# A hybrid state-space and pooling block on eight cores: the pooling branch is moved ahead of the first projection tiles

## The chip, the cores and the metric

The kernel runs on the 8 cores of one Trainium2 chip. Each core computes 64 of the 512 positions of the output. The metric is the device time in microseconds (us) of the slowest core, the median of several runs. PE is TensorE (PEld its weight loads), DVE is VectorE, ACT is ScalarE, POOL is GpSimd, and SP is SyncE, whose queue issues all DMAs here.

## What is computed

```python
h = rms_norm(x, norm_mix)
proj = h @ w_in                        # 2048 -> 2048
u, v = proj[..., :1024], proj[..., 1024:]
y_ssm = s5_mixer(u)                    # 64 groups of 16 channels, each drives 64 complex diagonal states;
                                       # scan over positions, Re(C s) + D u, gelu, then g * sigmoid(g @ w_glu + b)
y_pool = pool_mixer(v)                 # trailing means over 2/4/8/16 minus the token, a 256x256 map per group
x = x + concat([y_ssm, y_pool]) @ w_out
x = x + (silu(h2 @ w_gate) * (h2 @ w_up)) @ w_down    # h2 = rms_norm(x), 2048 -> 5632 -> 2048
return rms_norm(x)
```

All is float32. The state-space part needs every earlier position, so a core computes u for all 512 positions it sees; v is needed only for its own 64 positions and a halo of 16 (the near positions).

## The kernel before

The weights are cut into 169 tiles of 128 x 2048 floats (1 MB). `tile_stream` (L58) gives their order, and every core reads all of them in that order: 8 u tiles (two column halves of four row quarters each), 8 v tiles, 4 glu tiles with the pooling map behind the first, 16 tiles of the output projection (the pooling half, 8 to 15, first), then eleven blocks of gate, up and down tiles. Tiles are counted from 0. In the text u00 is tile ("u", 0, 0) and so on; the first half is u00 to u03, the second u10 to u13.

**Slots.** A tile is loaded by SP into one of 19 slots of 8 KB a partition (`raw_at`, L156). Three slots are free from the start, of which one is lent to `xg` (the near columns of the normed input); the others lie where H_hi and H_lo (the input split into two fp32r parts), xs, the tables and the state-space buffers lie, and come free only as these die: ten after the u tiles, the last six after the last output product of the states ("C", 3). `load` (L420) waits, in queue order, for the last use of the slot (`wait_tile`, L388), and the tiles behind it in the queue wait too.

**u tiles.** ACT copies a tile to `w_hi` in fp32r (`hi`, L469), DVE or, for tiles 1, 2 and 4, POOL writes the rest in place (`lo`, L729 and L791), and PE does three products (hi hi, lo hi, hi lo) for each of 4 row tiles and 4 position blocks: 48 matmuls (L1343 to L1345). The input is split in the same way (`x_hi` on ACT, `x_lo` on DVE, L797). ACT squares the 16 row tiles of x (L490), POOL adds the squares (L740), and PE sums them over partitions (`rstd`). Four buffers `sqb` hold squares not yet added.

**Tables.** DVE works out the parameters of the states (L823 to L965), then the powers of lambda, seven steps with the table of round 0 beside them (`powers_and_table`, `last_of_table`, L885 to L911), in small operations of which each waits for the one before (`settle`). POOL makes the output products of C (L690), and later the tables of rounds 1 to 3 (`lam_table`), each when the table before has been transposed by PE ("lamTr", "lamTi").

**State-space rounds.** Four rounds of 8 pairs of groups. Small PE jobs are placed by hand between the matmuls of the tiles (`place`, L328, by tile and step): the transposed tables, "ut" (u transposed), "bu", "Z" and "C". DVE does rot, front, own and y of each round (L985 to L1080), ACT evacuates and does gelu. The banks 4, 5 and 6, 7 of PSUM go round among these jobs by turns (freeB, freeC). Rounds 2 and 3 need the second half of u.

**The end.** After ("C", 3) come the gelu of round 3, glu, the output projection, the residual, and the feed-forward tiles, for which the input is held and each weight tile is used once.

Of the kernel before, what the change touches and what calls it, by code (L numbers as in the profile page):

```python
# [91 lines left out]
def plan_slots(offers, wanted, once=(), lent={}):  # L92

    free, slots, before = [], [None] * TILES, [None] * TILES
    for n in range(TILES):
        free = list(offers.get(n, ())) + free
        if wanted(n):  # L100
            slots[n] = s = free.pop(0)
            before[n] = max((m for m in range(n) if slots[m] == s), default=None)
            if s not in once and lent.get(n) != s:
                free.append(s)
    return slots, before


U_DONE = AT["v", 0, 0]
V_DONE = AT["glu", 0, 0]
SSM_DONE = AT["glu", 0, 1]  # L110

RAW_FRONT, RAW_XG, RAW_AFTER_SSM = (0, 1), 2, (7, 8, 9, 16, 17, 18)
EARLY_IN_XG, LATE_IN_XG = 2, V_DONE + 12
RAW_AFTER = {4: 4, 10: 4, 5: 5, 11: 5, 6: 6, 12: 6, 13: 6, 14: 7, 15: 7, 3: 7}
RAW_OFFERS = {0: RAW_FRONT, EARLY_IN_XG: (RAW_XG,), U_DONE - 1: tuple(RAW_AFTER), LATE_IN_XG: (RAW_XG,),
              LATE_IN_XG + 2: RAW_AFTER_SSM}
RAW_SLOT, RAW_BEFORE = plan_slots(RAW_OFFERS, lambda n: True, (), {EARLY_IN_XG: RAW_XG})  # L120

HI_SLOT, HI_BEFORE = plan_slots({0: (0, 1)}, split)
# [1403 lines left out]
```

## Time and profile before

| what | us |
|---|---|
| median of 3 runs | 687.37 (687.29 to 696.49) |
| the profiled execution, its own time | 687.77 |
| its span (first to last instruction, core 3, the slowest) | 686.2 |
| spans of the eight cores | 675.9 to 686.2 |
| busy: PE, DVE, POOL, ACT | 480.6, 197.5, 138.4, 77.5 |
| moved by DMA | 185.97 MB, mean 271 GB/s |

The profile is one execution, 1.6 us longer by its own time than by its span and 0.4 us above the median. Busy time counts work that ran, so an engine that waits shows as idle.

### The profile page before, as it was taken

The page shows a single profiled execution, that of the slowest core. Times are in us where ns is not written, and L with a number is a line of the kernel's source. Part 1 is how long each engine was busy: PE and PEld are TensorE (multiplying, and loading weights), DVE is VectorE, ACT ScalarE, POOL GpSimd, SP SyncE. Part 2 cuts the span into 40 slices and gives each one's busy share as a digit, 9 for nine tenths or more (in the row PEclk, how much of TensorE's full clock was granted, in tenths as well). Part 3 has the DMA queues.
Part 4 walks back from the last instruction along what each step waited for, and adds up shares of the span by engine and source line. Part 5 has one row for each costly group of instructions (what it writes and reads, how often), then busy time and mean ns, then how long its engine had stood idle before and what let it go on. Part 6 is the DMA issues. An engine that isn't in the chain of part 4 may idle for free.

```text
span 686.2 us, 8082 instructions; the slowest of 8 cores (675.9 to 686.2 us)
## 1 busy us (share of the span) xinstructions
PE 480.6 (70%) x3080; PEld 284.4 (41%) x3080; DVE 197.5 (29%) x355; ACT 77.5 (11%) x124; POOL 138.4 (20%) x151
## 2 busy tenths in 40 slices
PE   1980869989998998667565666666665656666563
PEld 1870657867553634442333333242423233232321
DVE  4898987798388202000000000000000000000001
ACT  4560140211310201100000000000000000000002
POOL 0594739798850000000000000000000000000000
PEclk9995786999999999999999999999999999999998
DMA  8902010446996999999999999999999999999981
GB/s 250 329 26 82 11 62 1 184 123 182 273 332 191 288 327 335 351 350 343 317 347 343 346 342 326 344 344 347 343 340 339 333 347 342 340 336 341 344 298 42
DMA packets 26117, 185.97 MB, mean 271 GB/s; under 512 B 2912, under 2 KB 2912, under 8 KB 3936
## 3 DMA queue, kind: packets, MB, share of 16 engines
q1 hardware_dynamic: 26080, 185.46, 80.9%
q8 instruction: 25, 0.41, 0.2%
q14 instruction: 12, 0.10, 0.1%
HBM read 184.93 MB, written 0.52 MB: 270 GB/s over the span
## 4 chain that ended last, share of the span: by engine, by line
SPq 54%; DVE 13%; DMA 12%; PE 11%; issue 5%; POOL 4%; ACT 1%; DVEq 0%; POOLq 0%; ACTq 0%
SPq L432 53%; DMA raw<-weights 10%; PE ps L1356 2%; PE ps L1343 2%; PE ps L1266 2%; DMA xs<-xT 2%; POOL lam L663 1%; PE ps L1344 1%; PE ps L1345 1%; DVE lam_tmp_dve L652 1%; POOL lam L651 1%; DVE par L784 1%; DVE ZZ L780 1%; DVE par L780 1%; DVE par L789 1%
## 5 line engine op out<-in xcount | busy, mean ns | idle before, releaser
L1223 PE MATMUL ps<-raw,H 128*64 128x256 f32 x1408 | 171.4, 384 | 101.4 <-DMA raw<-weights 101.4
L1223 PEld LDWEIGHTS ps<-raw,H 128*64 128x64 f32 x1408 | 111.0, 136 | 164.7 <-issue 141.8
L1223 PE MATMUL ps<-raw,F 128*64 128x512 f32 x352 | 86.4, 609 | 46.4 <-DMA raw<-weights 46.4
L1147 DVE SCALAR_TENSOR_TENSOR fr<-ps,fin,sl 128x256 f32<-128x256 f32 x11 | 5.3, 483 | 377.1 <-PE ps L1223 377.1
L765 POOL TENSOR_TENSOR gres<-res_row,gfin 128x512 f32<-128x512 f32 x1 | 1.3, 1272 | 477.4 <-DVE res_row L1204 477.4
L1343 PE MATMUL ps<-w_hi,H_hi 128*128 128x512 f32 x128 | 56.2, 439 | 35.5 <-DVE w_lo L794 20.0
L1223 PEld LDWEIGHTS ps<-raw,F 128*64 128x64 f32 x352 | 25.3, 137 | 96.0 <-issue 96.0
L1344 PE MATMUL ps<-w_lo,H_hi 128*128 128x512 f32 x128 | 53.8, 420 | 0.0
L1345 PE MATMUL ps<-w_hi,H_lo 128*128 128x512 f32 x128 | 53.4, 417 | 0.0
L1343 PEld LDWEIGHTS ps<-w_hi,H_hi 128*128 128x128 f32 x128 | 26.1, 204 | 42.4 <-issue 36.5
L1356 PE MATMUL ps<-raw,xg 128*80 128x512 f32 x64 | 31.6, 623 | 0.0
L1345 PEld LDWEIGHTS ps<-w_hi,H_lo 128*128 128x128 f32 x128 | 26.3, 206 | 6.1
L1344 PEld LDWEIGHTS ps<-w_lo,H_hi 128*128 128x128 f32 x128 | 26.3, 206 | 4.7
L579 ACT COPY F<-ps 128x256 f32<-128x256 f32 x11 | 4.1, 372 | 201.2 <-PE ps L1230 201.2
L663 POOL TENSOR_TENSOR lam<-lam,lam_tmp_pool 128x512 f32<-128x512 f32 (+5 forms) x24 | 24.1, 1004 | 3.4
L572 ACT ACTIVATE sl<-ps,fin 128x256 f32<-128x256 f32 x11 | 5.2, 474 | 171.7 <-PE ps L1223 171.7
L1266 PEld LDWEIGHTS ps<-u_ownT,bb 32*128 32x128 f32 x128 | 17.6, 209 | 10.8 <-issue 10.8
L740 POOL TENSOR_TENSOR sqsum<-sqsum,sqb 128x512 f32<-128x512 f32 x15 | 21.3, 1419 | 1.9
L652 POOL TENSOR_TENSOR lam_tmp_pool<-lam,powers_signed 128x512 f32<-128x512 f32 (+5 forms) x24 | 21.1, 881 | 0.0
L1266 PE MATMUL ps<-u_ownT,bb 32*128 32x64 f32 x128 | 19.9, 300 | 0.8 <-ACT u_ownT L532 0.8
L651 POOL TENSOR_TENSOR lam<-lam,powers 128x512 f32<-128x512 f32 (+5 forms) x24 | 19.3, 806 | 3.4
L732 POOL TENSOR_TENSOR w_lo<-raw,w_hi 128x2048 fp32r<-128x2048 f32 x3 | 14.2, 4736 | 24.6 <-ACT w_hi L474 24.4
(175 smaller groups left out, 443.5 us busy)
## 6 DMA issues: line engine op xcount, KB each, us to landing
raw<-weights SPq DMA_DIRECT2D x169, 1024.0 KB, 33.5
xs<-xT SPq DMA_DIRECT2D x3, 1024.0 KB, 18.4
bb<-blocks SPq DMA_DIRECT2D x1, 1536.0 KB, 27.5
xs<-xT SPq DMA_DIRECT2D x2, 512.0 KB, 10.8
c_in<-c_in SPq DMA_DIRECT2D x1, 512.0 KB, 4.0
x_rows<-x_own SPq DMA_DIRECT2D x1, 512.0 KB, 14.4
gfin<-norm_final SPq DMA_DIRECT2D x2, 256.0 KB, 15.3
out_rows<-res_row SPq DMA_DIRECT2D x2, 256.0 KB, 2.2
```

Of the source, the lines that this page charges most:

```text
L432: sp.dma_start(raw[RAW_SLOT[n]][:, :], weights[n]).then_inc(raw_full[RAW_SLOT[n]], 16)
L651: step(eng.tensor_tensor(dst, lam[:, :, ks, src], one_bc(lp, i, 0, r, n)[:, :, ks, :], mult))
L652: step(eng.tensor_tensor(t, lam[:, ::-1, ks, src], power_bc(lps, i, r, n)[:, :, ks, :], mult))
L663: last = eng.tensor_tensor(dst, dst, t, add)
L732: nc.gpsimd.tensor_tensor(w_lo[RAW_SLOT[n]][:, :], raw[RAW_SLOT[n]][:, :], w_hi[HI_SLOT[n]][:, :].bitcast(f32), sub).then_inc(lo_pool, 1)
L740: nc.gpsimd.tensor_tensor(sqsum[:, :], sqsum[:, :], sqb[k % len(sqb)][:, :], add).then_inc(sq_added, 1)
L1223: ins = mm(ps[OWN * h:OWN * h + OWN, bank, at_:at_ + n], stationary, moving[:, n * h:n * h + n], start=first, stop=last)
L1266: ins = mm(ps[:, 6 + c, OWN * k:OWN * k + OWN], bb[rows, o + P * n:o + P * n + P], u_ownT[rows, n, :], start=True, stop=True)
L1343: mm(o, H_hi[:, kt, ts_], hi[:, cols], start=kt == 0, stop=False)
L1344: mm(o, H_hi[:, kt, ts_], lo[:, cols], start=False, stop=False)
L1345: ins = mm(o, H_lo[:, kt, ts_], hi[:, cols], start=False, stop=kt == KT - 1)
L1356: ins = mm(ps[0:VT, a, :], xg[:, kt, :], raw[RAW_SLOT[n]][:, NW * s:NW * s + NW], start=kt == 0, stop=kt == KT - 1)
```

## The change

The new order of tiles is: 8 v tiles, u00, the pooling map, u01, output tiles 8, 9, 10, u02, output tiles 11 to 15, u03, the second half of u, 4 glu tiles, output tiles 0 to 7, then the feed-forward part as before.

```diff
-    t = [("u", half, kq) for half in range(2) for kq in range(4)]
-    t += [("v", half, kq) for half in range(2) for kq in range(4)]
-    t += [("glu", 0, 0), ("pool", 0, 0), ("glu", 1, 0)] + [("glu", half, 1) for half in range(2)]
-    t += [("out", kt, 0) for kt in (*range(8, 16), *range(8))]
+    t = [("v", half, kq) for half in range(2) for kq in range(4)]
+    t += [("u", 0, 0), ("pool", 0, 0), ("u", 0, 1)] + [("out", kt, 0) for kt in (8, 9, 10)]
+    t += [("u", 0, 2)] + [("out", kt, 0) for kt in range(11, 16)] + [("u", 0, 3)]
+    t += [("u", 1, kq) for kq in range(4)]
+    t += [("glu", half, kq) for kq in range(2) for half in range(2)]
+    t += [("out", kt, 0) for kt in range(8)]
```

**Slots.** There are 20, written out by hand. xs now lies where H_lo is written (`x_lo` writes over the x it reads), which frees three more slots at the start (six in all). Slots 3, 4, 16 to 19 wait for ("C", 3), slot 5 for the last gelu; the first tile that waits so is tile 40 of the stream, counted from 0 (it was tile 30).

```diff
+OLD, H_SLOTS, HI_SLOTS, SSM_SLOTS = (0, 1, 2), range(6, 14), (14, 15), (3, 4, 16, 17, 18, 19, 5)
+RAW_SLOT = [0, 1, 2, 3, 4, 5, 0, 1, 2, 3, 4, 5, 0, 1, 2, 3, 4, 5, 0, 1, 3,
+            2, 0, 1, 6, 10, 2, 7, 11, 0, 8, 12, 1, 6, 9, 13, 14, 15, 10, 2, *SSM_SLOTS]
```

**The order on SP's queue.** The constants, the near columns of x as an input of their own (0.66 MB), tiles 0 to 5, c_in, 6, x quarter 0, 7, 8, 9, x quarter 1, 10, 11, 12, x quarter 2, 13, 14, then

```diff
+            wait_aux(sp, ("jpool", 0))
+            sp.wait_ge(cf_rdy, 2)
+            sp.dma_start(bb[:, :], blocks).then_inc(bb_full, 16)
+            load(15)
+            load(16)
             load_x(3)
+            load(17)
+            sp.dma_start(res_row[:, :, :], x_own).then_inc(xo_full, 16)
+            for n in range(18, TILES):
                 load(n)
```

**DVE.** It scales the near columns first (`xg`), does the near sums, and then all parameters, all seven power steps, round 0's table and the last powers before the first `lo` of u00. All `lo` are DVE's.

```diff
+            nc.vector.tensor_tensor(xg[:, :, :], xn[:, :, :], gain.unsqueeze(2).to_broadcast([P, KT, VT]), mult) \
+                .then_inc(xg_rdy, 1)
             parameters_step()
+            near_sums()
+            parameters_until_phase()
+            near_mean_square()
+            parameters_after_phase(near_root)
+            powers_and_table(0, 6)
+            last_of_table()
+            last_powers()
...
+            x_lo(4, 8)
+            lo(U_TILES[1])
+            small_dve("pmx", 0)
             phase_table(nc.vector, step, settle, ph_tmp[0], 0, 2 * RK)
             dve.wait_ge(ph_rdy, 1)
+            x_lo(8, 12)
+            lo(U_TILES[2])
+            x_lo(12, 16)
+            lo(U_TILES[3])
+            small_dve("part", 0)
```

`near_mean_square` waits for a PE job "vr" placed behind tile 1. `x_lo` now waits for the square of its row tile too. "part" adds the pooling half of the output projection (banks 4, 5) to the residual. Later on DVE: lo(u12), own 0, lo(u13), rot 1, front 1, own 1, y 0, y 1, skip 1, rot 2 and so on.

**POOL.** It no longer does any `lo`. The order of adding squares around the tables:

```diff
             output_products(nc.gpsimd, step, settle)
+            nc.gpsimd.memset(cft[:, 0, 0:1], 0.0).then_inc(c_folded, 1)
+            add_squares(1, 4)
+            wait_tile(gp, NEAR_DONE)
+            output_blocks(nc.gpsimd, gp, step, settle)
+            add_squares(4, 12)
             gp.wait_ge(powers_rdy, 1)
             for r in range(1, ROUNDS):
                 wait_aux(gp, ("lamTi", r - 1))
                 lam_table(nc.gpsimd, step, settle, lam_tmp[1], r)
                 if r == 1:
+                    add_squares(12, KT)
```

**ACT.** There are three `sqb` buffers, so a square waits until the third before it has been added. The order, cut:

```diff
+            x_parts(0)      # x_hi of a quarter, then its four squares
...
+            small_act("lamTr", 0)
+            small_act("lamTi", 0)
+            x_parts(2)
+            hi(U_TILES[2])
+            x_parts(3)
+            hi(U_TILES[3])
...
+            small_act("lamTr", 2)
+            small_act("gelu", 0)
+            small_act("lamTi", 2)
+            small_act("u", 1)
+            small_act("ut", 1)
+            small_act("gelu", 1)
```

**PE.** The small jobs are placed anew: "pmat" behind step 3 of u00, "jpool" and round 0's tables in u01, "rstd" in u03; rounds 0 and 1 in u10 and u11 as before; "lamTr" 2 at step 13 of u12; C 0, "lamTi" 2 in u13, and behind u13's last step C 1, ut 1, bu 2 and Z 2; behind the second glu tile "lamTr" 3, "lamTi" 3, bu 3, Z 3, C 2 and C 3, the order of which is

```diff
+        place(24, 15, ("C", 1), ("ut", 1))
+        place_bu(2, (24, 15), (24, 15), (24, 15), (24, 15))
+        place(24, 15, ("Z", 2))
+        place(26, 3, ("lamTr", 3), ("lamTi", 3))
+        place_bu(3, (26, 3), (26, 3), (26, 3), (26, 3))
+        place(26, 3, ("Z", 3), ("C", 2), ("C", 3))
```

## Rows read from the trace of the kernel before

**Rows 1.** The page, the span in 40 slices of 17.2 us.

```profile
DMA  8902010446996999999999999999999999999981
GB/s 250 329 26 82 11 62 1 184 123 182 273 332 191 288 327 335 351 350 343 317 347 343 346 342 326 344 344 347 343 340 339 333 347 342 340 336 341 344 298 42
```

**Rows 2.** Windows, all engines: stretch, busy times, PEclk, DMA share, GB/s.

```profile
300.00:640.00 340.00, 215.33 (x1468) 114.21 (x1466) 4.35 (x9) 7.62 (x18) 0.00 (x0) 0.99 1.00 341
640.00:674.60 34.60, 22.65 (x132) 9.64 (x128) 0.48 (x1) 0.85 (x2) 0.00 (x0) 1.00 0.78 270
674.60:686.20 11.60, 2.51 (x12) 1.09 (x12) 3.08 (x9) 3.65 (x7) 1.27 (x1) 0.79 0.12 45
0.00:34.00 34.00, 19.85 (x77) 16.24 (x78) 22.84 (x51) 16.62 (x25) 9.55 (x8) 1.00 0.93 289
```

**Rows 3.** Waits of SP's queue up to 230 us: total, times, longest.

```profile
SPq L390 <- PE ps L1345: 124.6, 6, 30.1
SPq L450 <- DVE H_lo L800: 34.2, 1, 34.2
```

**Rows 4.** Timeline, start and length: ("C", 3) on PE and y 3 on DVE.

```profile
226.07 0.69 PE L1288 MATMUL ps<-SS,cf 128*32 128x64 f32 x32
...
226.96 0.29 DVE L1079 TENSOR_TENSOR y_sb<-ps,du 128x128 f32<-128x128 f32 x1 [1.30 <-PE ps L1288]
```

**Rows 5.** Waits of PE up to 230 us, the longest.

```profile
PE ps L1343 <- DVE w_lo L794: 20.0, 1, 20.0
```

**Rows 6.** DVE groups with POOL idle (28.5 to 34.7 us).

```profile
L789 DVE SCALAR_TENSOR_TENSOR par<-par 128x32 f32<-128x32 f32 x5 | 0.9, 189 | 0.2
```

**Rows 7.** DVE groups with POOL busy (43.5 to 58.5 us).

```profile
L784 DVE TENSOR_SCALAR par<-par 128x32 f32<-128x32 f32 x2 | 2.6, 1285 | 0.2
```

**Rows 8.** Windows of DVE alone: stretch, busy (count), PEclk, DMA.

```profile
58.70:66.70 8.00, 7.01 (x34) 0.50 0.34 105
85.00:90.10 5.10, 4.79 (x14) 0.73 0.00 0
```

**Rows 9.** Windows of PE alone: stretch, busy (count), PEclk, DMA share, GB/s.

```profile
20.00:38.00 18.00, 18.00 (x81) 1.00 0.86 285
71.00:76.50 5.50, 5.49 (x14) 0.50 0.00 0
104.00:117.00 13.00, 13.00 (x63) 0.52 0.01 2
```

**Rows 10.** Windows of the v products (L1356) on PE.

```profile
203.40:211.30 7.90, 7.90 (x18) 1.00 0.76 232
```

**Rows 11.** PE groups from 227 to 290 us: the pooling half's output tiles.

```profile
L1223 PE MATMUL ps<-raw,pmx 128*64 128x512 f32 x64 | 15.0, 622 | 0.0
```

**Rows 12.** Windows of POOL alone: the tables of rounds 2 and 3.

```profile
127.70:154.60 26.90, 24.55 (x28) 1.00 0.43 144
169.30:187.70 18.40, 16.11 (x29) 1.00 0.90 268
```

**Rows 13.** ACT groups of the whole span.

```profile
L474 ACT CAST w_hi<-raw 128x2048 fp32r<-128x2048 f32 x7 | 13.3, 1905 | 30.8 <-DMA raw<-weights 19.6 <-PE ps L1345 11.2
L490 ACT ACTIVATE sqb<-xs 128x512 f32<-128x512 f32 x15 | 8.8, 628 | 6.9 <-POOL sqsum L740 6.9
L536 ACT ACT_TABLE_LOAD x1 | 1.3, 1283 | 0.0
```

**Rows 14.** Timeline: u10 begins; lo(u12); y 0 behind own 1; last part of bu 2.

```profile
91.84 0.78 PE L1343 MATMUL ps<-w_hi,H_hi 128*128 128x512 f32 x1
...
130.69 2.29 DVE L794 TENSOR_TENSOR w_lo<-raw,w_hi 128x2048 fp32r<-128x2048 f32 x1 [2.38 <-ACT w_hi L474]
...
170.12 0.29 DVE L1079 TENSOR_TENSOR y_sb<-ps,du 128x128 f32<-128x128 f32 x1 [0.17 <-DVE SS L1064]
...
181.54 1.10 PE L1266 MATMUL ps<-u_ownT,bb 32*128 32x64 f32 x8
```

**Rows 15.** POOL groups up to 94 us: the adding of squares.

```profile
L740 POOL TENSOR_TENSOR sqsum<-sqsum,sqb 128x512 f32<-128x512 f32 x15 | 21.3, 1419 | 1.9
```

More of the change, by code:

```diff
@@ L89, in slot8, with emit @@
     return k // 8 * 8 + k % 4 * 2 + k % 8 // 4
[L92 to L122, printed above, removed]
+U_TILES = [n for n in range(TILES) if split(n)]
+NEAR_DONE = AT["v", 1, 3]
+LAST_FRONT = AT["u", 0, 3]
+GLU = AT["glu", 0, 0]
+OLD, H_SLOTS, HI_SLOTS, SSM_SLOTS = (0, 1, 2), range(6, 14), (14, 15), (3, 4, 16, 17, 18, 19, 5)
+RAW_SLOT = [0, 1, 2, 3, 4, 5, 0, 1, 2, 3, 4, 5, 0, 1, 2, 3, 4, 5, 0, 1, 3,
+            2, 0, 1, 6, 10, 2, 7, 11, 0, 8, 12, 1, 6, 9, 13, 14, 15, 10, 2, *SSM_SLOTS]
+SLOTS = 20
+RAW_SLOT += [RAW_SLOT[-SLOTS + k % SLOTS] for k in range(TILES - len(RAW_SLOT))]
+RAW_BEFORE = [max((m for m in range(n) if RAW_SLOT[m] == RAW_SLOT[n]), default=None) for n in range(TILES)]
+FIRST_SSM = RAW_SLOT.index(16)
+HI_SLOT = {n: k % 2 for k, n in enumerate(U_TILES)}
+HI_BEFORE = {n: U_TILES[k - 2] if k > 1 else None for k, n in enumerate(U_TILES)}
 HI_COUNT = [sum(split(m) for m in range(n + 1)) for n in range(TILES)]
 RAW_USE = [RAW_SLOT[:n + 1].count(RAW_SLOT[n]) for n in range(TILES)]
-def lo_by_pool(n):
-    return n in (1, 2, 4)
-def emit(nc, xT, x_own, weights, small, blocks, c_raw_in, norm_final, out):
+def emit(nc, xT, x_near, x_own, weights, small, blocks, c_raw_in, norm_final, out):
     f32, f32r, i32 = mybir.dt.float32, mybir.dt.float32r, mybir.dt.int32
@@ L368, in emit @@
         turn = {}
-        for kinds in (("Z", "C", "jglu", "jres"), ("rstd", "lamTr", "lamTi", "ut", "bu", "rms")):
+        for first, kinds in ((1, ("Z", "C", "jglu", "jres")),
+                             (0, ("vr", "pmat", "jpool", "rstd", "lamTr", "lamTi", "ut", "bu", "rms"))):
             for n, j in enumerate(j for j in aux_order if j[0] in kinds):
-                turn[j] = n
+                turn[j] = first + n
         LAST_C = ("C", ROUNDS - 1)
@@ L601, in _ @@
[L601 to L623 removed]
+            small_act("near sq", 0)
@@ new lines, in _ @@
+            small_act("trig", 0)
+            small_act("near root", 0)
+            small_act("v", 0)
+            x_parts(0)
+            act.wait_ge(raw_full[RAW_SLOT[U_TILES[0]]], 16 * RAW_USE[U_TILES[0]])
+            for k in range(4):
+                first_hi(k)
+            small_act("v", 1)
+            x_parts(1)
+            small_act("pl", 0)
+            hi(U_TILES[1])
+            small_act("pm", 0)
+            small_act("lamTr", 0)
+            small_act("lamTi", 0)
+            x_parts(2)
@@ L626, in _ @@
+            small_act("gelu", 1)
+            small_act("lamTr", 3)
+            small_act("lamTi", 3)
+            small_act("gelu", 2)
+            small_act("gelu", 3)
+            small_act("gl", 0)
+            small_act("sg", 0)
+            small_act("rsq", 0)
+            small_act("rsq", 1)
+            small_act("root2", 0)
+            for i in range(FB):
+                small_act("silu", i)
+                small_act("F", i)
             for b in range(2):
```

418 lines of the change are left out of this document (205 added, 213 removed).

## The prediction, made before the changed kernel was run

> **What bounds the kernel now.** I read the strip of the span first. From 171 us to 675 us the DMA engines are busy nearly throughout at 330 to 350 GB/s, while the eleven slices ahead of that hold gaps [rows 1]. All 169 weight tiles (177 MB) have to be streamed once, so the end is set by when the stream becomes unbroken and how many bytes are left then. The reader should see in the windows that the stream moves 341 GB/s from 300 to 640 us, thins to 270 over the last 34.6 us before the last landing, and that 11.6 us of work follow it [rows 2]. Ahead of it SP's queue is what waits: 124.6 us for the u products to free slots and 34.2 us for H_lo [rows 3]. The tile that waits for the last output product, ("C", 3), is tile 30; that product ends at 226.76 and y 3, which frees its bank, at 227.25 us [rows 4]. I call this moment LC. From LC to the end of the span it takes 459 us, with 139 tiles to issue.
>
> **The end rule for the changed kernel.** There the queue stands before tile 40. All tiles before it can land ahead of LC (below), so 129 tiles and the final gain are left: 129 x 1.0486 + 0.52 = 135.8 MB. The thin last stretch carries 34.6 us x 270 GB/s = 9.3 MB; the other 126.5 MB at 341 GB/s take 371 us; with some 2.8 us to start the idle stream again and 11.6 us of tail the span ends at LC + 371 + 34.6 + 2.8 + 11.6 = LC + 420 [rows 2]. PE doesn't starve the stream: behind LC it needs some 30 us up to the first gate tile, and seven slots are given at LC, two by glu and eight by the output tiles within them, 17 tiles or over 50 us of stream. So ten tiles more are ahead, worth 459 - 420 = 39 us, and the change gains only if LC moves by less than 39 us. It comes out even at LC = 266.
>
> **The front, step by step.** Times are from the span's start.
>
> *The v tiles hide.* They are loaded at once at 289 GB/s, 3.6 us each [rows 2]; the near columns have landed at about 7.4 us. On PE 18 v records took 7.9 us, so a tile of 8 is 3.5 us [rows 10], the first at the half clock more. v ends near 45 us, and tile 1 near 21.5, which holds "vr" and with it DVE's `near_mean_square` some 3 us.
>
> *DVE's chain does not hide.* Nothing of u can begin before DVE has done all parameters and powers. Before, that cost one wait of PE, 20.0 us for the `lo` of u03 [rows 5], since three u tiles had gone ahead of it. An operation with its `settle` takes 0.19 us and 0.1 us of gap with POOL idle [rows 6]: xg 1.5, the first exponential 3.8, near sums 1.5, up to the phase 3.8, the wait for "vr" and its operations 4, second exponential 3.9, root 1.4, the rest 4.9. That is 32.5 us, and POOL's output products start there. With POOL at work the same small operations take 1.29 us [rows 7]: 13.6 us went by for what is 4.9 us alone, a factor of 2.8. Power steps 0 to 3 with their table cost 8.0 us alone, less some for two x_lo among them, so 7.1 [rows 8]; POOL's products, three squares and the blocks fill 20 us beside them, so they take 7.1 x 2.8 = 20, to 52.5. Steps 4 and 5 (2.4 and 3.2 alone) meet four more squares: 7.5. Step 6 takes 5.1 [rows 8], the last powers 1.6: 66.7. A quarter of `lo` and x_lo 0: u00 starts at 68.8 (before: 14.2). Bounds: wholly unstretched 53, every step stretched 75.
>
> *u00 to u02.* 81 matmuls took 18.0 us at full clock, so a tile of 48 is 10.7 [rows 9]. After its 20 us of idling PE ran the first 14 in 5.5 us at granted 0.50, 2.7 us more than at full clock [rows 9]; here it idles as long. u00 with 2.7 and pmat 2.0 ends at 84.2; the pooling map 2.0; u01 with jpool 0.65 and two tables 2.1 at 99.6; three output tiles at 1.9 (64 records in 15.0 us are eight tiles [rows 11]) at 105.2. lamTi 0 is done at 95.6, and ACT does x_parts(2) only behind it: copies, four x_hi, four squares at 0.63 and `hi` 1.9 [rows 13] end at 104.1, `lo` at 106.7. So PE waits 1.5 us; u02 ends at 117.4, the five output tiles at 126.8.
>
> *The hold before u03.* x_square(15) needs square 12 added, and POOL adds 12 only behind round 1's table. Squares 8 to 11 are added by 106 (1.42 us each [rows 15]). A table took 26.9 us beside a busy DVE and 18.4 beside an idle one [rows 12]; DVE has little to do here, so I take 20: 126. Then one addition 1.4, the square 0.6, `hi` 1.9, `lo` 2.6: u03 starts at 132.5, a wait of 5.7, and ends at 144.7 with rstd 1.5. Its cover is gone because POOL's work moved, not because there is more. The roots and the mean are done beside u03; memset and the first u row 1.2: u10 starts at S = 145.9. Before it was 91.8 [rows 14].
>
> **u10 to LC.** u10: 10.7, slow u rows 1.5, ut 1.1, bu 4.4, Z 2.1, S + 19.8. u11: 10.7, tables 2.1, bu 4.4, Z 2.1, S + 39. POOL's table 2 starts when lamTi 1 is out, S + 26, and takes 24 to 26.9: u12 meets it at step 13 (S + 48.4), waits 2 us and ends at S + 53. u13 with C 0 and lamTi 2: S + 65.4. DVE's piece from lo(u12) to y 0 lasted 130.69 to 170.12 us, 39.4 us [rows 14]; it starts at S + 29, since `hi` of u12 stands behind lamTi 1 on ACT, and ends at S + 68.4. A wait is added here: ACT does gelu 0 ahead of lamTi 2 and the u rows, and gelu 0 waits for y 0. Behind it: table load 1.3 [rows 13], gelu 0.55, lamTi 1.2, four more u rows, ut 1.1 on PE: bu 2 ends at S + 80.2. From there to LC it was 182.64 to 227.25, 44.6 us [rows 4, 14], with the same DVE steps in the same order. Sum: LC = S + 125 = 271 (before: u10's start + 135.4). DMA: tiles 33 to 37 are issued when u13 is done, 38 and 39 behind the two glu tiles at S + 84 to 88, so all have landed some 25 us before LC.
>
> **The sum.** LC = 271, the span 691. That is 4.8 us more than the 686.2 of the profiled execution; its own time stands 1.6 us over its span and 0.4 over the median of 687.37. So 687.4 + 4.8 = 692 us.
>
> A rule that speaks against the change: beside the rows [rows 9] in which PE ran at 0.50 after idling, and again 13 us at 0.52 from 104 us on, some 15 us after a gap of 5 us, the Trainium skill (TensorE: Matmul & The Clock Gate, Part 1: The HAM clock gate) says that the clock falls when PE has idled and comes back only after it has been kept busy. By that rule the 5.7 us before u03 can cost a spell at half clock as well.
>
> **The rivals.**
>
> *DVE isn't stretched (faster).* For it: POOL's seven products and three squares are only 12 us of work, and DVE could slip between them. Against: over 15 us such operations went at 1.29 us [rows 7]. u00 starts at 53, 16 us earlier, and all behind it too, 676; if the squares also come round in time before u03, 5.7 less, 670. Faster by over 2% (measured here, 2% or 13.7 us is about what can be told from no change) needs LC at 252.
>
> *POOL paces both halves (slower).* The tables take the 26.9 us of round 2 throughout [rows 12]: 6.9 more before u03, and from u10 to LC the 135.4 us of before instead of 125, since lamTr 2 and 3 and DVE's front and own steps are all held by it. 692 + 6.9 + 10.4 = 709. It decides from the point at which table 1 runs beside lo and x_lo. For it: two of three tables were long. Against: DVE has gaps before u03.
>
> *Half clock (slower).* 13 us at half clock do 6.5 us of work [rows 9]. Such a spell in u03 and another in u10 or u11 cost 13: 705.
>
> *The stream is not what the end hangs on (slower).* If the ten tiles ahead don't come off the end, 731 = LC + 459 and 1.6. Against: 1.00 of DMA busy over 340 us [rows 2].
>
> **How the numbers follow.** Forecast 0.58; DVE not stretched 0.17; POOL paces 0.15; half clock 0.07; stream 0.03. So faster by over 2% 0.17, slower by over 2% 0.25, within 0.58. The range 674 to 708 leaves out the lower half of the first rival and the upper ends of the others.
>
> **What the profile of the changed kernel would show.** PE's first u matmul at 66 to 71 us (53 would make the first rival right). DVE's par and powers operations at 1.1 to 1.3 us from 32 to 52 us. A wait of `hi` or `lo` of u03 that ends with a POOL addition, 4 to 8 us. The last L1288 group at 266 to 276 us, an idle DMA stretch of 20 to 30 us right before, and then a stream with no gap that lasts 405 to 412 us. The forecast is wrong if LC is under 252 or over 281, or if the stretch behind LC is not within 5 us of 420.

## The result, and the profile after

The changed kernel takes 705.92 us, median of 4 runs (704.05 to 706.75); the kernel before took 687.33 in the same comparison. The ratio is 1.028, 95% interval 1.0239 to 1.032: slower by 2.8%. The prediction said 692, no change. That was not so; 705.9 still lies in its range of 674 to 708, near the upper end and at the number of its half-clock rival. The profiled execution took 705.1 us with a span of 703.5 (core 0; the other cores 695.9 to 703.5). Beside experiments 1 to 4 the kernel before scattered from 685.7 to 707.3 us, so these four are read by their traces more than by their times; beside the others its median was 685.3 to 686.9.

First the strip, to be read beside [rows 1]; PEclk is the granted clock in tenths, a slice is 17.6 us.

```profile
PEclk9985898899898585588888999999999999999997
DMA  8994187700558530799999999999999999999991
GB/s 257 333 342 172 37 252 250 234 5 11 170 191 295 174 120 0 218 331 339 342 347 336 342 326 352 338 338 342 336 337 346 335 346 334 347 341 334 339 343 79
```

The stream is unbroken from slice 17 on, some 284 us; before it was from 227. Ahead of it slice 16 is empty: the queue stands before tile 40. PEclk is lowest in slices 4, 14, 16 and 17, and slices 7 and 8 (u02 and u03), 11 and 13 aren't full either; the forecast had allowed for a low clock behind the first wait alone.

Timeline of the end of the chain, to be read beside [rows 4]:

```profile
282.10 1.11 PE L1330 MATMUL ps<-SS,cf 128*32 128x64 f32 x32 [11.08 <-DVE SS L1081]
283.42 0.29 DVE L1096 TENSOR_TENSOR y_sb<-ps,du 128x128 f32<-128x128 f32 x1 [1.57 <-PE ps L1330]
283.79 1.47 SPq L413 DMA_DIRECT2D raw<-weights  x3
```

LC, the moment at which y 3 gives back the bank of C 3, is 283.7 us instead of 227.25, and 0.1 us later the queue issues. Windows, columns as in [rows 2]:

```profile
109.70:115.70 6.00, 5.98 (x15) 4.70 (x16) 2.65 (x3) 4.12 (x7) 5.00 (x12) 0.52 0.98 322
136.00:139.20 3.20, 3.04 (x7) 2.51 (x8) 2.21 (x2) 1.91 (x1) 0.00 (x0) 0.50 1.01 317
187.00:193.00 6.00, 6.00 (x27) 4.23 (x26) 5.79 (x6) 0.00 (x0) 5.57 (x5) 0.51 0.01 4
232.30:244.20 11.90, 11.45 (x98) 10.76 (x100) 4.41 (x7) 0.00 (x0) 10.32 (x20) 0.50 0.50 160
255.00:284.00 29.00, 9.76 (x149) 8.82 (x147) 24.02 (x42) 0.50 (x2) 0.00 (x0) 0.57 0.01 1
283.70:703.50 419.80, 292.95 (x1898) 152.20 (x1898) 13.53 (x33) 19.97 (x40) 1.27 (x1) 0.94 0.96 325
```

From LC to the end it takes 419.8 us (it was 459), with 29 us of idle DMA right before. So the ten tiles ahead came off the end as worked out, 39 us; but LC moved by 56.5, and 17 us were lost. Waits of PE up to 290 us, beside [rows 5]:

```profile
PE ps L1385 <- DVE H_lo L806: 26.6, 1, 26.6
PE ps L1385 <- DVE w_lo L799: 8.3, 2, 4.6
PE ps L1330 <- DVE y_sb L1096: 4.7, 1, 4.7
```

The first is the front, and u00 starts at 69.0. The second is two waits for low parts, 4.6 us ahead of u02 and 3.65 ahead of u03. The third is new: C 1 waits for own 1, and last for y 0, which stands right behind own 1 on DVE and empties the bank of C 0; bu 2 is queued behind C 1.

### The profile page after: what moved, and what is told of

The parts are those of the page before. It is cut to its first block, busy times and chain, and to the rows that moved or that the text cites. A ratio compares the mean times of both kernels' runs of the same rounds, so it can differ in the third digit from the quotient of the medians.

```text
span 703.5 us, 8119 instructions; the slowest of 8 cores (695.9 to 703.5 us)
## 1 busy us (share of the span) xinstructions
PE 497.9 (71%) x3080; PEld 296.8 (42%) x3080; DVE 189.5 (27%) x365; ACT 78.6 (11%) x126; POOL 116.8 (17%) x149
## 4 chain that ended last, share of the span: by engine, by line
SPq 40%; PE 24%; DVE 16%; DMA 12%; issue 4%; ACT 3%; DVEq 0%; ACTq 0%
SPq L413 39%; DMA raw<-weights 12%; PE ps L1263 7%; PE ps L1385 4%; PE ps L1387 3%; PE ps L1386 3%; PE ps L1308 2%; DVE powers L786 2%; DVE hT L786 2%; DVE ZZ L786 1%; PE ps L1396 1%; DVE ZZ L1072 1%; DVE lam L663 1%; DVE hA L786 1%; DVE ZT L786 1%
## 5 line engine op out<-in xcount | busy, mean ns | idle before, releaser
L1263 PE MATMUL ps<-raw,H 128*64 128x256 f32 x1408 | 174.7, 396 | 72.8 <-DMA raw<-weights 72.8
L1263 PEld LDWEIGHTS ps<-raw,H 128*64 128x64 f32 x1408 | 111.8, 141 | 138.3 <-issue 105.1
L1263 PE MATMUL ps<-raw,F 128*64 128x512 f32 x352 | 88.5, 627 | 39.3 <-DMA raw<-weights 39.1
L675 POOL TENSOR_TENSOR lam<-lam,lam_tmp_pool 128x512 f32<-128x512 f32 (+5 forms) x24 | 26.0, 1083 | 3.4
L1308 PE MATMUL ps<-u_ownT,bb 32*128 32x64 f32 x128 | 23.4, 338 | 3.5 <-ACT lamT L525 1.5
L1308 PEld LDWEIGHTS ps<-u_ownT,bb 32*128 32x128 f32 x128 | 21.1, 246 | 7.9 <-issue 7.9
L1396 PEld LDWEIGHTS ps<-raw,xg 128*80 128x80 f32 x64 | 10.0, 161 | 30.8 <-issue 30.8
L799 DVE TENSOR_TENSOR w_lo<-raw,w_hi 128x2048 fp32r<-128x2048 f32 x7 | 16.1, 2295 | 24.3 <-ACT w_hi L463 24.3
L806 DVE SCALAR_TENSOR_TENSOR H_lo<-xs,consts,H_hi 128x512 fp32r<-128x512 f32 x16 | 16.0, 1052 | 17.9 <-ACT sqb L479 17.7
```

The lines of the kernel that those rows point to most:

```text
L675: last = eng.tensor_tensor(dst, dst, t, add)
L799: nc.vector.tensor_tensor(w_lo[RAW_SLOT[n]][:, :], raw[RAW_SLOT[n]][:, :], w_hi[HI_SLOT[n]][:, :].bitcast(f32), sub).then_inc(lo_dve, 1)
L806: nc.vector.scalar_tensor_tensor(out=H_lo[:, k, :], in0=xs[:, k, :], scalar=gain[:, k:k + 1], in1=H_hi[:, k, :].bitcast(f32), op0=mult, op ...
L1263: ins = mm(ps[OWN * h:OWN * h + OWN, bank, at_:at_ + n], stationary, moving[:, n * h:n * h + n], start=first, stop=last)
L1308: ins = mm(ps[:, 6 + c, OWN * k:OWN * k + OWN], bb[rows, o + P * n:o + P * n + P], u_ownT[rows, n, :], start=True, stop=True)
L1396: ins = mm(ps[0:VT, 4 + a, :], xg[:, kt, :], raw[RAW_SLOT[n]][:, NW * s:NW * s + NW], start=kt == 0, stop=kt == KT - 1)
```

## The experiments

Where I read a run by its trace I take the end of the last C product, "C 3" in the table (0.5 us ahead of LC as defined), since that is found in the same way in all cores; where a text below says by how much y 3 moved, it is this end; the eight cores of one execution give eight readings. Figures: median of the eight, lowest to highest.

| kernel | u00 starts | C 3 ends | from there to the end | time |
|---|---|---|---|---|
| before | 14.1 | 226.6 (224.1 to 229.1) | 455.1 (451.1 to 459.4) | 687.3 |
| after | 68.7 | 281.6 (277.8 to 283.9) | 418.7 (416.6 to 422.1) | 705.9 |
| GpSimd after the powers | 54.3 | 271.9 (270.0 to 285.0) | 419.8 (417.5 to 422.2) | 705.4 |
| gelu 0 later | 68.5 | 277.0 (275.7 to 281.0) | 420.8 (418.0 to 423.4) | 703.4 |
| squares early | 68.9 | 274.3 (271.1 to 279.8) | 418.0 (416.5 to 420.1) | 699.8 |
| additions before table 1 | 68.8 | 282.5 (280.2 to 286.3) | 420.7 (417.4 to 425.2) | 710.6 |
| tile 20 early | 68.8 | 276.9 (275.9 to 278.9) | 419.1 (416.7 to 423.1) | 701.4 |
| waits filled | 68.5 | 274.3 (273.7 to 276.9) | 418.5 (416.9 to 421.8) | 700.8 |
| y 3 held | 68.5 | 297.1 (296.7 to 298.6) | 420.2 (418.7 to 422.5) | 722.0 (one run) |
| together | 55.1 | 266.1 (262.8 to 270.3) | 416.4 (414.6 to 421.0) | 690.3 |
| phase table later | 55.0 | 257.1 (255.6 to 263.8) | 418.0 (414.6 to 421.3) | 682.2 |
| the same, waits filled | 55.1 | 255.1 (254.0 to 264.0) | 416.4 (414.3 to 421.3) | 682.0 |
| phase table last | 54.8 | 261.4 (260.9 to 264.7) | 418.4 (416.2 to 421.5) | 686.1 |
| factor early | 55.4 | 254.8 (252.6 to 256.2) | 419.4 (416.2 to 421.9) | 677.8 |

**1. GpSimd waits for the powers.** Square 3 gets a buffer of its own, since c_in is read later.

```diff
+            gp.wait_ge(powers_rdy, 1)
             gp.wait_ge(factor_rdy, 1)
             gp.wait_ge(c_full, 16)
             output_products(nc.gpsimd, step, settle)
```

> Undoes one part of the cost of the front: POOL begins its products only after DVE's parameter chain has stored its powers. Theory A (POOL's products and additions stretch the DVE chain, in the trace of after it ends at 66.7 us): the chain ends near 50, u00 starts at 52 to 54 instead of 69.0, all that follows comes 12 to 16 us earlier, the last C products and y 3 near 268 to 272 instead of 283.7, and by the rule that the span ends 420 us behind y 3 the time is 690 to 694. Theory B (the chain is as long without POOL): u00 starts at 69 or later, and the time is 706 or more. Theory C (the later tiles and the squares of x hold the u tiles instead): u00 starts at 52 to 54, but u02 or u03 gives it back, and the time is 698 to 706.

DVE groups from 32 to 40 us, two of after, then one of this kernel:

```profile
L786 DVE TENSOR_TENSOR powers<-powers 128x128 f32<-128x128 f32 x2 | 2.5, 1242 | 0.2
L664 DVE TENSOR_TENSOR lam_tmp_dve<-lam,powers_signed 128x32 f32<-128x32 f32 x1 | 0.2, 181 | 0.0
```

```profile
L790 DVE TENSOR_TENSOR powers<-powers 128x128 f32<-128x128 f32 x4 | 1.2, 292 | 0.4
```

The same multiplication takes 292 ns alone and 1242 beside GpSimd, 950 more. One operation of GpSimd in after, from 31 to 45 us, lasts about as long:

```profile
L711 POOL TENSOR_TENSOR cfo<-cfo,cft 128x512 f32<-128x512 f32 x1 | 1.3, 1264 | 0.1
```

So an operation of VectorE that is held loses most of one operation of GpSimd's. Not every one is held: the second row, in the same window of after, took 181 ns. From 31.4 to 48.9 us GpSimd began 13 operations of over 0.5 us, and 14 of VectorE's 27 took 0.6 to 1.4 us, the other 13 their 0.18 to 0.29. So the number held is near GpSimd's count and half of VectorE's, and the 1.29 us each that the prediction took from [rows 7] holds for about every second operation. The Trainium skill (SBUF — State Buffer, SBUF: two separate sides) says that a VectorE operation with two SBUF inputs and a GpSimd operation that reads SBUF exclude each other for the whole instruction. The 950 ns more beside one of 1264 agree with that.

The chain ends at 50.8 instead of 66.7 us and u00 starts at 54.3: the stretching is shown, 14.4 us of it at u00. It isn't all kept. ScalarE's timeline of this kernel:

```profile
67.03 0.63 ACT L482 ACTIVATE sqb<-xs 128x512 f32<-128x512 f32 x1 [1.12 <-POOL sqsum L749]
72.61 0.63 ACT L482 ACTIVATE sqb<-xs 128x512 f32<-128x512 f32 x1 [4.94 <-POOL sqsum L749]
73.14 0.57 ACT L548 COPY PL<-ps 128x512 f32<-128x512 f32 x1
```

The squares of x's second quarter now wait for additions behind GpSimd's products and blocks, and the pooling copy PL waits behind them, so PE idles 3.6 us ahead of the pooling map. C 3 comes 9.7 us earlier. Cores 6 and 7 of this execution ran at granted 0.85 over their span, and their C 3 ended at 285.0 and 281.5; the other six lie at 270.0 to 275.3. The time (696.4 to 713.7, median 705.4) hangs on those two and decides nothing by itself; by the trace theory C holds, with a gain of 10 of 14 us.

**2. gelu 0 behind ut 1 on ScalarE.**

```diff
-            small_act("gelu", 0)
             small_act("lamTi", 2)
             small_act("u", 1)
             small_act("ut", 1)
+            small_act("gelu", 0)
```

> ScalarE does gelu 0 behind lamTi 2, u 1 and ut 1 instead of ahead of them. Theory A (the gelu, with its table load, stands ahead of the copies that bu 2 waits for, 1.6 us, and what follows hangs on bu 2): bu 2 starts at 229 to 231 instead of 232.3, y 3 comes 1.5 to 4 us earlier, and the time is 702 to 704. Theory B (bu 2 is held by something else, or y 3 hangs on gelu 0): y 3 stays within 1 us of 283.7, and the time is 705 to 707.

In after, with its releasers:

```profile
225.96 1.28 ACT L536 ACT_TABLE_LOAD   x1 [17.32 <-DVE y_sb L1096]
227.47 1.05 ACT L525 COPY lamT<-ps 128x512 f32<-128x512 f32 x2
228.41 0.68 ACT L501 ACTIVATE U_own<-ps,rtok 64x512 f32<-64x512 f32 x1
232.27 1.08 PE L1308 MATMUL ps<-u_ownT,bb 32*128 32x64 f32 x4 [1.10 <-ACT u_ownT L532]
```

ScalarE stood 17.3 us for y 0 with lamTi 2 and the rows behind it. Without that (core 0) U_own is copied at 221.0, and bu 2 starts at 226.7, 5.5 us earlier. C 3 is 4.6 earlier by the medians, of which 1.0 was there at u10's start already, where the edit does nothing. Theory A, in size at the upper end of its range.

**3. The squares of x's third quarter ahead of pm and the tables' copies.**

```diff
+            x_parts(2)
             small_act("pm", 0)
             small_act("lamTr", 0)
             small_act("lamTi", 0)
-            x_parts(2)
             hi(U_TILES[2])
```

> ScalarE does the high parts and squares of x's third quarter ahead of pm, lamTr 0 and lamTi 0 instead of behind them. Theory A (PE's 4.6 us wait ahead of u02 is for this quarter's parts on ScalarE and then VectorE, and the half clock in u02 is what follows that wait): u02 starts at 105.5 to 107 instead of 109.7, no stretch at half clock behind it, ScalarE is free for u03's high parts, y 3 is 5 to 9 us earlier, the time is 697 to 701. Theory B (out 8 to 10 and u03's tile 20 hold the row of tiles whatever ScalarE does): u02 starts earlier, but u03 still starts at 135 to 137, since its tile lands at 131.5, and the time stays at 704 to 706.

u02 starts at 106.5, 1.4 us behind out 10, and from 107 to 114 us PE runs at granted 1.00. y 3 is 7.3 us earlier, the time 699.8: theory A. But the wait ahead of u03 is 5.4 us now, and the timeline says for what:

```profile
119.61 7.20 SPq L413 DMA_DIRECT2D raw<-weights  x4
121.94 0.63 ACT L479 ACTIVATE sqb<-xs 128x512 f32<-128x512 f32 x1 [6.03 <-POOL sqsum L746]
127.19 1.90 ACT L463 CAST w_hi<-raw 128x2048 fp32r<-128x2048 f32 x1 [4.63 <-DMA raw<-weights]
131.74 0.77 PE L1385 MATMUL ps<-w_hi,H_hi 128*128 128x512 f32 x1 [5.36 <-DVE w_lo L799]
```

Square 15 is done at 122.6; the high part of u03's tile starts when the tile lands, 4.6 us later. Both theories got a part: y 3 is as early as A has it, the hold of u03 is B's (median wait 3.7 us, 3.5 in after).

**4. All additions ahead of table 1.**

```diff
-            add_squares(4, 12)
+            add_squares(4, KT)
```

> GpSimd adds all squares ahead of table 1 instead of the last four behind it. By the prediction's step (square 15 waits for addition 12 behind the table, and u03 for square 15) u03 starts 3 to 5 us earlier than 136.2, and the time is 701 to 703. By the rival that the trace of after speaks for (u03's own tile 20 was issued at 125.6 and landed at 131.5, and the split of it ended at 135.9) u03 starts within 0.5 us of 136.2, and the time is 705 to 707, or a few us more if table 1 then ends late for Z 1.

Squares and additions are done by 120.8 us (core 2), and u03 still waits:

```profile
132.60 1.90 ACT L463 CAST w_hi<-raw 128x2048 fp32r<-128x2048 f32 x1 [16.17 <-DMA raw<-weights]
137.37 0.77 PE L1383 MATMUL ps<-w_hi,H_hi 128*128 128x512 f32 x1 [4.98 <-DVE w_lo L797]
```

The median over the cores is 4.6 us of wait and a start at 136.5 (after: 3.5 and 135.9). ScalarE had stood 16.2 us for the tile. The prediction's cause for this wait falls. C 3 moves by 0.9 us; the time was 704.7 to 719.8.

**5. Tile 20 early.**

```diff
-            for n in range(18, TILES):
+            for n in (20, 18, 19, *range(21, TILES)):
                 load(n)
```

with slots 0, 1, 3 for tiles 20, 18, 19 (were 3, 0, 1).

> u03's tile 20 goes into a buffer that out 9 gives back (free at 102), and is issued ahead of tiles 18 and 19, instead of into one that out 11 gives back (free at 125.6). Nothing else is changed. Theory A (the landing of tile 20 at 131.5 was what u03's high and low parts waited for; behind it comes square 15, which ScalarE ends at 129.7 and which stands ahead of them): tile 20 lands before 118, u03 starts at 133 to 134.5 instead of 136.2, and the time is 1.5 to 4 us less than that of the changed kernel on this chip. Theory B (the landing did not matter): u03 stays at 136 and the time with it. Tile 19, which out 15 needs at 130.7, now comes last; if it lands later than that, out 15 waits and the gain is lost.

The tile landed at 114.4 (core 2) instead of 131.5 (core 0 of after), and the next in line shows in the timeline:

```profile
125.87 7.67 POOL L746 TENSOR_TENSOR sqsum<-sqsum,sqb 128x512 f32<-128x512 f32 x4
127.23 0.63 ACT L479 ACTIVATE sqb<-xs 128x512 f32<-128x512 f32 x1 [16.93 <-POOL sqsum L746]
127.77 1.88 ACT L463 CAST w_hi<-raw 128x2048 fp32r<-128x2048 f32 x1
132.64 0.47 PE L1385 MATMUL ps<-w_hi,H_hi 128*128 128x512 f32 x1 [2.36 <-DVE w_lo L799]
```

With the landing out of the way it is the addition behind table 1 that holds square 15 and with it the high part. In core 0 of after the two causes lay 1.8 us apart, and the landing was the later; it was so in all eight cores, by 0.4 to 2.5 us. The wait is 1.4 us (median; 3.5 in after) and u03 starts at 134.4 (135.9), since in some cores out 15 now waits for its tile 19. C 3 is 4.7 us earlier, more than the 1.5 that u03's start gained: u03 took 12.1 us and not 14.4 and u10 20.0 and not 21.5 (medians), so the shorter wait had less half clock behind it. Theory A, a little more than its range.

**6. The waits filled with work that nobody reads.** 18 and 14 products ahead of u02 and u03, and 32, 12 and 6 transposes ahead of C 1, ut 1 and bu 2:

```diff
+                if n == U_TILES[2]:
+                    wait_emptied(pe, ("lamTi", 0))
+                    fill(18, 6, True)
+                elif n == U_TILES[3]:
+                    fill(14, 6, True)
```

> TensorE does work whose result nobody reads in its waits: 18 products of 128x128 by 128x512 ahead of u02, 14 ahead of u03, and 32, 12 and 6 transposes of 128x128 ahead of C 1, ut 1 and bu 2. No wait of another engine changes. Theory A (the half clock behind each wait is what the wait itself costs): u02 runs 10.7 us instead of 13.9, u03 about 11.5 instead of 14.6, bu 2 and Z 2 about 6.5 us instead of 11.8; y 3 comes 7 to 12 us earlier, and the time is 694 to 699. Theory B (the clock falls for other reasons, the waits only coincide with it): the spells at half clock stay, and the time is 704 to 708. Theory C (the added work costs power and brings more spells elsewhere): u02 is at full clock but u10 to u13 lose what it gained.

Windows of this kernel, core 6:

```profile
109.70:115.70 6.00, 5.72 (x26) 4.60 (x25) 0.94 (x2) 3.85 (x7) 4.71 (x14) 1.00 0.96 313
187.00:193.00 6.00, 6.00 (x29) 4.96 (x28) 4.39 (x3) 1.91 (x1) 5.57 (x5) 1.00 0.31 113
225.00:236.00 11.00, 10.53 (x109) 9.32 (x109) 5.44 (x7) 0.50 (x2) 10.09 (x13) 0.69 1.00 317
```

The first and third stretch stood at 0.52 and 0.50 in after. The second stood at 0.51 there in core 0 alone and at 1.00 in the other seven cores, so it says little. u02 starts at 109.2 as in after (109.4), so none of its parts came sooner, and it takes 11.1 us instead of 13.9; u03 takes 12.1 instead of 14.4 and bu 2 5.8 instead of 8.2 (4.8 to 7.3 by core). C 3 is 7.3 us earlier. The time is 700.8, 1.8 above theory A's range; its ratio to before, 1.0229 (1.0196 to 1.0262), overlaps that of the changed kernel, so the traces decide here and not the time. Theory A for u02, u03 and in part bu 2: the half clock is a cost of the wait, paid behind it. This agrees with the rule of the Trainium skill that the prediction named (TensorE: Matmul & The Clock Gate, Part 1: The HAM clock gate).

**7. y 3 held.** 250 transposes that nobody reads ahead of C 3.

> The changed kernel with 250 transposes of 128x128 that nobody reads ahead of C 3 on TensorE (0.134 us each, 33.5 us, of which 11 lie in the wait for the states that is there already). Theory A (the end follows y 3 by 417 to 422 us, since from y 3 on the stream never stops): y 3 comes 20 to 24 us later and the span ends 20 to 24 us later, at 720 to 727, with the stretch behind y 3 unchanged. Theory B (the stretch behind y 3 has slack, in TensorE's work or in the DMA queues): the stretch behind y 3 gets shorter than 412 us, and the time is 706 to 718.

```profile
268.31 28.98 PE L1371 MATMUL ps<-consts 128*128 128x128 f32 x250
297.23 0.69 PE L1330 MATMUL ps<-SS,cf 128*32 128x64 f32 x32
```

They took 0.116 us each, so C 3 moved by 15.5 us and not by 20 to 24. The cores' spans moved by 17.0 (medians), and the stretch behind was 420.2 (418.7 in after). Theory A, with its shift mis-sized. The profiled execution took 722.0 and the only other run 740.4, so this rests on the eight cores of one execution.

**8. Together.** Edits 1, 2, 3 and 5, with the waits that they had shown taken out: GpSimd adds squares 1 to 7 ahead of its products and all others ahead of table 1, x's fourth quarter is loaded behind tile 13, ScalarE makes u02's high part ahead of squares 9 to 11, ut 1 stands ahead of C 1.

> The edits that the readings ask for, together: GpSimd starts behind VectorE's powers, adds squares 1 to 7 first, then does its products and blocks, then adds 8 to 15, then table 1; ScalarE does the parts of x in the order in which they land, pm, the tables' copies between them, and gelu 0 behind ut 1; x's fourth quarter is loaded behind tile 13, tile 20 early; ut 1 stands ahead of C 1 on TensorE. Worked out from the trace of after: u00 starts at 54.7, u01 ends at 85 to 88, out 8 to 10 at 91 to 93, u02 at 102 to 104, out 11 to 15 at 111 to 113, u03 at 122 to 124, u10 starts at 124 to 127 (152.4 in after), y 3 at 246 to 256, and the time is 668 to 678, under that of the kernel before on the same chip. Rival (the waits move instead of going: each step is held by the next piece of VectorE or ScalarE): u10 starts at 132 to 142, and the time is 680 to 692.

The time is 690.3, ratio to before 1.0074 (1.0054 to 1.0094); u10 starts at 138.8 (core 6). u02, which was to end at 102 to 104, starts at 101.9, behind a wait of 7.4 us. DVE's timeline:

```profile
96.53 2.83 DVE L812 SCALAR_TENSOR_TENSOR H_lo<-xs,consts,H_hi 128x512 fp32r<-128x512 f32 x4 [0.24 <-DVE ph L704]
99.29 2.38 DVE L805 TENSOR_TENSOR w_lo<-raw,w_hi 128x2048 fp32r<-128x2048 f32 x1
```

The low parts stand behind the phase table, which took 19.7 us (76.6 to 96.3) beside GpSimd's blocks, additions and the start of table 1. The rival holds in time (680 to 692) and in kind: a wait moved, to a piece of VectorE.

**9. The phase table behind u03's low parts.**

```diff
-            phase_table(nc.vector, step, settle, ph_tmp[0], 0, 2 * RK)
-            dve.wait_ge(ph_rdy, 1)
             x_lo(8, 12)
             lo(U_TILES[2])
             x_lo(12, 16)
             lo(U_TILES[3])
+            phase_table(nc.vector, step, settle, ph_tmp[0], 0, 2 * RK)
+            dve.wait_ge(ph_rdy, 1)
```

> The kernel with the edits together, with one more: VectorE makes its phase table behind u03's low parts instead of ahead of x's third quarter, and ScalarE empties lamTr 0 ahead of square 11. Theory A (in the kernel with the edits together the phase table, 76.8 to 96.3 beside GpSimd's additions, stands ahead of the low parts that u02 waits for, 7.4 us): u02 starts at 93 to 96 instead of 101.9, u10 at 125 to 130 instead of 138.8, y 3 is 8 to 13 us earlier, and the time is 676 to 682, 1 to 1.5% under the kernel before. Theory B (the next wait, of out 15's tile 19 behind out 11, or of u03's parts, takes the place): u10 starts at 132 to 137, and the time is 683 to 688.

682.2 us, ratio 0.9919 (0.9888 to 0.9949). PE goes from out 10 to u02 and from out 15 to u03 with no wait, as theory A has it (u02 at 91.4, median). The phase table takes 16.0 to 17.2 us by core, over half of it beside table 1 (10.1 us where GpSimd is idle, in after), and the wait ahead of u10, 1.65 us in after, is longer, here in core 1 (6.6 us in core 3):

```profile
PE ps L1392 <- ACT U L504: 4.7, 1, 4.7
```

So something of B was there too: u10 started at 129 to 131, and the time lies at the upper end of A's range.

**10. The same with the waits behind u13 filled.**

> The kernel with the later phase table, with transposes of 128x128 that nobody reads in TensorE's waits behind u13: 6 ahead of ut 1, 8 ahead of bu 2, 8 ahead of lamTi 3, 9 ahead of bu 3, 50 ahead of C 2, 70 ahead of C 3. Theory A (the half clock there follows the waits): bu 2 goes from 7.3 to about 5 us, bu 3 from 6.7 to about 5, y 3 comes 3 to 6 us earlier and the time is 3 to 6 us less than without the fill. Theory B (this work is too light to bring the clock back, or its waits are too short to matter): bu 2 and bu 3 stay at 6.5 to 7.5 us, and the time stays within 1.5 us of that without it.

682.0 against 682.2 us: no gain, though bu 2 takes 4.8 to 6.3 us in six of eight cores, where it took 7.3 to 8.2 in all of them. Theory A was right about the clock in those six cores and wrong about the time. Of the gain little arrives: in core 5 bu 3 starts at 224.1 with the fill and 224.5 without, and C 3 is 2 us earlier by the medians (255.1 and 257.1). The two cores in which bu 2 stayed at 8.2 are also the last, with C 3 at 263.7 and 264.0 as in the latest core without the fill (263.8), and the slowest core is the time. So this run does not show what the fill would give if it worked in every core.

**11. The phase table behind u10's low parts too, and u10's tile issued ahead of out 15's.**

> The kernel with the later phase table, with that table behind u10's low parts as well, and with u10's tile issued ahead of out 15's. Theory A (in the kernel with the later table 6.6 us of TensorE's wait ahead of u10 are VectorE's phase table, 104.4 to 121.5 beside GpSimd's table 1, which stands ahead of u10's low parts): u10 starts at 123 to 126 instead of 129.8, y 3 is 4 to 7 us earlier, at 249 to 253 in most cores, and the time is 3 to 7 us less, 675 to 679 on a chip on which the kernel before takes 686 to 687. Theory B (the end of the row of tiles hangs by now on GpSimd's tables 2 and 3 or on the rows' factor): y 3 stays within 2 us, and the time at 680 to 683.

A miss: 686.1 us, 4 us more, ratio 0.9994 (0.9973 to 1.0016), and neither theory gave a loss. DVE's and ScalarE's timelines:

```profile
128.37 0.16 DVE L997 TENSOR_SCALAR vtok<-ps 128x4 f32<-128x4 f32 x1 [0.17 <-DVE ph L705]
...
130.49 0.48 DVE L1213 MEMSET U<- 64x512 f32 x1 [0.30 <-DVE rtok L827]
```

```profile
131.07 1.85 ACT L504 ACTIVATE U<-ps,rtok 128x512 f32<-128x512 f32 x3 [2.24 <-DVE U L1213]
```

The tokens' factor stands behind the table in DVE's order, U's rows need the factor, and u10 needs the rows' banks. u10 starts 5.9 us behind u03, where it was 5.6 in experiment 9, so the table's place gained nothing. The loss came from elsewhere. The second half of the edit shows in PE's waits (core 6):

```profile
PE ps L1270 <- DMA raw<-weights: 2.5, 1, 2.5
```

Out 15 waited 2.0 to 3.2 us for its tile in all eight cores (none to 2.3 in experiment 9), and u03 started 1.6 us later. Behind it u10 and u11 took 24.0 and 23.1 us instead of 21.9 and 20.1, of which u12 gave 3.2 back (medians); why they were slower is not shown. The row of experiment 9 had said as much: u10's wait ended with U's rows and not with its low parts, and I had read it as the table's place ahead of the low parts.

**12. The factor early, the table in DVE's idle time.**

```diff
-        place(20, 9, ("rstd", 0))
+        place(14, 15, ("rstd", 0))
...
             nc.vector.memset(U[0:OWN, U_INDEX[3], :], 0.0).then_inc(u_cleared, 1)
+            phase_table(nc.vector, step, settle, ph_tmp[0], 0, 2 * RK)
```

> The kernel with the later phase table (u10 at 128.9 to 130.9, time 682.2), with the tokens' factor summed and its root taken behind u02 (the squares are all added at 92.7) instead of in u03, and the phase table behind the clearing of U, in VectorE's idle time from 126 on. In the kernel with the table last, the factor stood behind the table and U's rows behind the factor, so that u10 started 5.9 us behind u03. Theory A (u03's rows then go out as soon as u03 ends): the wait ahead of u10 falls from 6.6 to 1.7 us, u10 starts at 123 to 128, y 3 lies at 250 to 257, and the time is 3 to 6 us under that of the kernel with the later table, 676 to 680 where the kernel before takes 686 to 687. Theory B (the phase table, now at 126 to 137, holds u11's low parts and round 0 instead): u11's tile waits for its low parts from u10's end on, y 3 stays at 255 to 261, and the time is 681 to 686.

```profile
124.46 0.48 DVE L1211 MEMSET U<- 64x512 f32 x1 [5.41 <-PE ps L1394]
```

```profile
PE ps L1392 <- ACT U L504: 1.6, 1, 1.6
```

U is cleared as soon as u03 ends, PE's wait ahead of u10 is 1.65 us, u10 starts at 125.9 (core 3; 127.1 by the median, 3.0 earlier than in experiment 9). 677.8 us (677.1 to 680.2), ratio 0.9882 (0.9859 to 0.9905): 1.2% faster than the kernel before, with the new order of tiles kept. Theory A. The gain is that of all edits together; the order of tiles alone, with the front as it was in the changed kernel, lost.

## Why the prediction was right and where it was wrong

The forecast of no change failed, and by its own sign: it was to be wrong with LC over 281, and LC is 283.7. The end rule and the front held, the part between them did not. Of what the profile was to show, the first u product (69.0, said 66 to 71), the idle stretch of the DMAs (29 us, said 20 to 30) and the stream (283.8 to 691.9, 408 us, said 405 to 412) came true; the last C product (282.1, said 266 to 276) and u03's wait (3.65 us and ended by a landing, said 4 to 8 and ended by an addition) did not. That the time lies in the range is owed to the range's width.

**The end rule** held in size and in kind. 420 was worked out, 419.8 measured in the profiled core; over the changed kernel and the 12 of the experiments, C 3 lying at 253 to 299 us, the stretch was 414 to 425 in every core, and when only y 3 was moved the end moved with it. Ten tiles are worth 36 us by the cores' medians (455.1 - 418.7), 39 by the slowest. The break-even was put at LC 266; in the table C 3 at 261.4 gives the time of before, at 266.1 it is 0.7% slower, at 257.1 0.8% faster, so it lies at LC 262 by the cores' medians.

**The front** held step by step: DVE's chain to 66.7 (66.7), u00 at 69.0 (68.8) and ending at 84.5 (84.2), u01 at 99.8 (99.6), out 10 at 105.1 (105.2). Experiment 1 shows the cause: GpSimd's work, not DVE's own. The factor of 2.8 was right for the chain, though not as a price of each operation. The rival of an unstretched DVE is excluded for this kernel.

**u02** was the first step to fail. The prediction gave it a wait of 1.5 us and full clock. The wait was 4.6, since the four x_lo took 6.7 us beside GpSimd's additions, which I hadn't weighed there, and 6 us at half clock followed: 13.9 us instead of 10.7. It ended 6.2 us late.

**u03's wait** was 3.65 instead of 5.7 us, and its cause was wrong. I named the addition behind table 1. It did end late (129.1), but tile 20 waits in the queue for the buffer of out 11; it was issued at 125.6 and landed at 131.5. The timeline of after:

```profile
125.55 7.37 SPq L413 DMA_DIRECT2D raw<-weights  x4
127.70 5.78 POOL L746 TENSOR_TENSOR sqsum<-sqsum,sqb 128x512 f32<-128x512 f32 x4
129.07 0.63 ACT L479 ACTIVATE sqb<-xs 128x512 f32<-128x512 f32 x1 [15.23 <-POOL sqsum L746]
131.61 1.90 ACT L463 CAST w_hi<-raw 128x2048 fp32r<-128x2048 f32 x1 [1.91 <-DMA raw<-weights]
133.61 2.29 DVE L799 TENSOR_TENSOR w_lo<-raw,w_hi 128x2048 fp32r<-128x2048 f32 x1 [2.67 <-ACT w_hi L463]
```

I had followed the slots behind LC and not those of the u tiles. Experiment 4 takes the addition away and gains nothing, 5 takes the landing away and 2.1 of 3.5 us of wait go. u03 then ran slower as well, 14.6 us instead of 12.2: at granted 0.50 from 136 to 139.2 us and 0.80 from there to 146. With u10's start 0.4 us later behind it, S was 152.4 instead of 145.9.

**From u10 to LC** it was 131.3 us instead of 125. The 135.4 us of before, beside which the prediction set its 125, rests on a misread row: 91.84 [rows 14] is the last group of u03's products, between two tables, and u10 begins at 94.71 (before, core 3):

```profile
93.61 1.35 PE L1245 MATMUL ps<-consts,lam 128*128 128x128 f32 x8
94.71 0.48 PE L1343 MATMUL ps<-w_hi,H_hi 128*128 128x512 f32 x1
```

So before it was 132.5, and the 131.3 measured after are about the same. The 125 was added up from its own terms and does not hang on that row. The 10.4 us of the rival in which POOL paces both halves do: they are 7.5 with the right row, and the rival 706 in place of 709. Of the terms of the 125, u10 took 1.7 more (a mean of granted 0.81 from 166 to 175), and u11, at half clock from 187 to 193 in this core alone, 3.8 more. y 0 came 4.8 us late, at S + 73.2 instead of S + 68.4, since lo(u13) waited for hi(u13), and that for the buffer of u11. gelu 0 ahead of the copies acted as priced. bu 2 took 8.2 us at half clock where I had 4.4. The rest, bu 2's end to LC, was 43.2 (44.6). Together 7.2 us, of which 6.3 arrived at LC.

**The sum.** 283.7 - 271 = 12.7 us: 6.5 up to u10's start (3.1 of the wait ahead of u02, 3.2 and 2.4 of slower TensorE in u02 and u03, less 2.1 for u03's wait) and 6.3 behind it. So most of the miss is the clock: the step that failed is the term of full clock from u02 on, which the sum put at nothing behind every wait but the first. Filling the waits took back 7.3 of the 12.7 us. The half-clock rival priced two spells at 6.5 us each and got the time, 705. Its mechanism was there, but that the sum came out was luck in part: five shorter stretches, in u02, u03, u10, u11 and bu 2, cost 1.7 to 3.8 us each, and the first and the last were not among its places. Its 0.07 was too low for a chain in which PE waits four times, and [rows 9] had shown such a spell 15 us behind a gap. That the waits bring such a spell on is shown by experiment 6 for u02 and u03, and for bu 2 in part. The rival in which POOL paces both halves (709) came near the time by accident: table 1 took 21.1 us and not 26.9, u03 didn't wait for it, and its second half rests on the misread row.

Three things stay open. Why cores 6 and 7 of experiment 1 ran at granted 0.85 over their span. What brings the half clock in u10 and u11, ahead of which PE's last wait was only 1.65 us: u10 took 20.0 us in some cores and 24.6 in others of the same execution, in experiment 12 too. And whether the spells behind u13 matter, since experiment 10 left the slowest cores as they were.

## What to carry to other kernels

Find the moment from which the transfers never stop again and count the bytes left there: that turned every edit here, good or bad, into one number. Price a wait of TensorE at its length plus what the clock takes behind it (here 3.2 us behind a wait of 4.6, 2.4 behind one of 3.65), and put moved work where the engine beside it is idle: the same phase table took 10.1 us alone, and 16.0 to 17.2 and 19.7 next to GpSimd. When a step is moved past others, follow each tile's buffer back to who gives it up: the wait that ends last is often a landing a few us behind the one that looks guilty.
